# The mid-layer norm's squares: partly added by GpSimd, the rest summed by TensorE

## The diff under test

GpSimd adds the squares of part 1 to those of part 0, and then those of part 2, in place. TensorE no longer sums part by part between the banks. After the last bank it opens the sum's bank, waits for GpSimd, sums the two blocks that hold the first three parts, waits for the last square and sums part 3. That is four products a layer in place of eight.

```diff
-            "x_ready", "squares", "fox_z", ...
+            "x_ready", "squares", "added", "fox_z", ...
...
                         close_bank(ins, n)
-                        if s == 0 and g == 1:
-                            ssb = open_bank(pe, f"ss{ssn}")
-                        if s or g:
-                            squares(ssb, ssn, 2 * s + g - 1, nsqs[l])
                     free_slot(f"{l}wo{s}", f"{l}xo{2 * s + 1}")
-                close_bank(squares(ssb, ssn, 3, nsqs[l]), f"ss{ssn}")
+                b = open_bank(pe, f"ss{ssn}")
+                need(pe, "added", 2 * (l + 1))
+                for k in range(2):
+                    mm(b[:, 0:T], ones[:, :], nsqs[l][:, k, :], start=k == 0, stop=False)
+                need(pe, "squares", 4 * ssn + 4)
+                for k in range(KD - 2, KD):
+                    ins = mm(b[:, 0:T], ones[:, :], nsqs[l][:, k, :], start=False, stop=k == KD - 1)
+                close_bank(ins, f"ss{ssn}")
...
+                o = nsqs[l]
+                for g in range(1, 3):
+                    need(gp, "squares", 4 * (2 * l + 1) + g + 1)
+                    if g > 1:
+                        need(gp, "added", 2 * l + 1)
+                    nc.gpsimd.tensor_tensor(o[:, 0:2, :], o[:, 0:2, :], o[:, 2 * g:2 * g + 2, :],
+                                            ALU.add).then_inc(S["added"], 1)
+                need(gp, "added", 2 * l + 2)
```

More of the change, by code:

```diff
@@ L232, in trunk @@
             "consts", "rows_in", "x_in", "smallw_in", "vecs", "sq_ready", "std_ready", "h_ready",
-            "x_ready", "squares", "fox_z", "fox_e", "fox_l", "fox_F", "max_ready", "exp_ready", "p_ready",
+            "x_ready", "squares", "added", "fox_z", "fox_e", "fox_l", "fox_F", "max_ready", "exp_ready", "p_ready",
             "css", "cstd", "cn_ready", "sel_ready", "shift_ready", "k_ready", "tanh_ready", "masks", "amasks", "w_zero",
```

## The program it belongs to

```python
def rmsnorm(x, g):
    xf = x.astype(jnp.float32)
    y = xf * lax.rsqrt(jnp.mean(xf * xf, axis=-1, keepdims=True) + RMS_EPS)
    return (y * g.astype(jnp.float32)).astype(x.dtype)

def reference(x, ...):
    for l in range(DEPTH):                      # DEPTH = 2
        h = rmsnorm(x, g_mix[l])
        ...                                     # three token mixers and their gates
        x = x + merged @ w_out[l]
        h2 = rmsnorm(x, g_ffn[l])               # the norm in the middle
        if l % 2 == 0:
            y = swiglu(h2, ffn_w_gate[l // 2], ffn_w_up[l // 2], ffn_w_down[l // 2])
        else:
            y = moe_ffn(h2, router_w[l // 2], ...)   # top 2 of 8 experts
        x = x + y
    return rmsnorm(x, g_final)
```

## The kernel as it stood

| | |
|---|---|
| median of 3 runs | 1946.18 us (1941.5 to 1951.0) |
| the profiled execution, its own time | 1940.98 us |
| its span | 1939.2 us |
| mean granted clock of TensorE | 0.986 |
| TensorE busy | 1866.9 us (96%) |
| VectorE, ScalarE busy | 362.0 us (19%), 260.8 us (13%) |
| GpSimd busy | 49.6 us (3%), 98 instructions |
| output projection (L845) on TensorE | 56.2 us, 3% of the chain that ended last |

### Profiler output for the unedited kernel

How to read it: one execution, slowest core, us unless ns; L and a number is a source line. 1 busy time by engine, 2 the same in 40 slices (tenths; PEclk the granted TensorE clock), 3 DMA queues, 4 the chain that set the end, 5 groups by cost and what they waited for, 6 DMA issues and landing times.

```text
span 1939.2 us, 42075 instructions
## 1 busy us (share of the span) xinstructions
PE 1866.9 (96%) x19404; PEld 1228.6 (63%) x19404; DVE 362.0 (19%) x760; ACT 260.8 (13%) x514; POOL 49.6 (3%) x98
## 2 busy tenths in 40 slices
PE   6999999999999999999799999999999999999996
PEld 5788878788887778878535445353454535445354
DVE  1355133100001555232310101001010010100102
ACT  1324111100001333120100000100001000100001
POOL 3000200000000001100000000000000000000000
PEclk9999999999999999999799999999999999999998
DMA  6432212443434332221989999999999999999970
GB/s 189 148 130 88 89 45 87 175 172 131 171 112 132 120 108 88 89 84 48 380 335 369 363 366 416 354 373 357 356 399 369 376 357 364 387 370 389 353 267 23
DMA packets 122838, 462.08 MB, mean 238 GB/s; under 512 B 9566, under 2 KB 20496, under 8 KB 106288
## 3 DMA queue, kind: packets, MB, share of 16 engines
q1 hardware_dynamic: 122672, 459.46, 62.8%
HBM read 458.39 MB, written 1.05 MB: 237 GB/s over the span
## 4 chain that ended last, share of the span: by engine, by line
PE 96%; DVE 2%; ACT 1%; DMA 1%; issue 1%; SPq 0%; DVEq 0%; ACTq 0%
PE bank L1002 30%; PE bank L383 25%; PE bank L1028 15%; PE bank L885 4%; PE bank L675 3%; PE bank L845 3%; PE bank L958 2%; PE bank L716 2%; PE bank L832 1%; PE bank L967 1%; PE bank L1013 1%; PE bank L422 1%; PE bank L369 1%; DMA slot<-in_ffn_w_gate 0%; PE bank L759 0%
## 5 line engine op out<-in xcount | busy, mean ns | idle before, releaser
L1002 PE MATMUL bank<-slot,xg 128*32 128x512 f32 (+1 forms) x6144 | 582.1, 539 | 0.0
L383 PE MATMUL bank<-h,slot 128*128 128x256 f32 x2176 | 486.5, 383 | 7.5 <-ACT rel L1454 5.3
L383 PEld LDWEIGHTS bank<-h,slot 128*128 128x128 f32 x2176 | 414.0, 192 | 70.0 <-issue 13.7
L1002 PEld LDWEIGHTS bank<-slot,xg 128*32 128x32 f32 x6144 | 198.4, 110 | 371.0 <-issue 368.9
L1028 PE MATMUL bank<-slot,aT 128*32 128x256 f32 x5376 | 293.4, 379 | 0.0
L1028 PEld LDWEIGHTS bank<-slot,aT 128*32 128x32 f32 x5376 | 173.4, 110 | 115.0 <-issue 2.7
L2125 DVE TENSOR_TENSOR av<-gs,bank 128x512 f32<-128x512 f32 (+1 forms) x48 | 29.8, 621 | 618.2 <-PE bank L1002 618.2
L885 PE MATMUL bank<-hid,slot 128*128 128x256 f32 x352 | 77.0, 379 | 0.9 <-DVE hid L1992 0.9
L885 PEld LDWEIGHTS bank<-hid,slot 128*128 128x128 f32 x352 | 66.9, 190 | 10.2 <-issue 1.2
L1593 ACT ACTIVATE gs<-bank 128x512 f32<-128x512 f32 (+1 forms) x48 | 25.2, 543 | 284.6 <-PE bank L1002 284.5
L1599 ACT ACTIVATE aT<-bank 128x512 f32<-128x512 f32 (+1 forms) x48 | 23.2, 544 | 288.9 <-PE bank L1013 288.9
(11 more groups left out here) (400 smaller groups left out, 1190.3 us busy)
## 6 DMA issues: line engine op xcount, KB each, us to landing
slot<-in_moe_w_gate SPq DMA_DIRECT2D x32, 2048.0 KB, 11.6
slot<-in_moe_w_up SPq DMA_DIRECT2D x32, 2048.0 KB, 15.5
slot<-in_moe_w_down SPq DMA_DIRECT2D x32, 2048.0 KB, 10.6
slot<-in_moe_w_gate SPq DMA_DIRECT2D x32, 1536.0 KB, 7.7
slot<-in_moe_w_up SPq DMA_DIRECT2D x32, 1536.0 KB, 11.6
slot<-in_moe_w_down SPq DMA_DIRECT2D x32, 1536.0 KB, 8.5
slot<-in_w_in SPq DMA_DIRECT2D x20, 2048.0 KB, 8.2
slot<-in_ffn_w_gate SPq DMA_DIRECT2D x5, 2048.0 KB, 7.8
```

Of the source, the lines that this page charges most:

```text
L383: ins = mm(o, w[:, k, c:c + n], rhs[:, k, :], start=k == 0, stop=k == nk - 1)
L1002: ins = mm(banks[b0 + g][32 * p:32 * p + 32, 0:width], xg[:, k, 32 * g:32 * g + 32], w[:, kk, p * width:(p + 1) * width], start=k == 0, st ...
```

## Timing with the edit

The kernel needs nearly the same time, 0.41% less.

The changed kernel takes 1935.21 us, the median of 15 runs (1933.68 to 1942.29); the kernel before, run beside it 15 times, takes 1944.23 us (1939.5 to 1951.0). The ratio is 0.9959, with a 95% interval of 0.9947 to 0.9970: 8.0 us less (5.8 to 10.3), where 3.4 us were forecast.

The account below looks back on a forecast made before the run. The prediction took TensorE to set the pace in each layer's output projection. From 1946.2 us it took 1.68 us in each of two layers, 3.4 us in all, for a forecast of 1943 us, range 1937 to 1950 us.

Parts of the forecast that it names:

- The products' price: Output projection of each layer: one part's sum costs TensorE 0.84 us, so two parts' sums push its end back 1.68 us.
- GpSimd off the path: During bank 3 of the output projection: GpSimd's additions, 1.32 us each, end some 4 us before the sum is needed.
- The loads of the next stage: After the output projection: they wait for the last bank or for x, and come as much earlier, 1.68 us a layer.
- The tail keeps its length: After the last bank: two products replace part 2's sum and two follow the last square, so its length stays the same.
- What goes is 1.68 us in each of two layers, 3.4 us in all: Output projections of both layers: the whole saving is the sums of parts 0 and 1 ahead of the last bank's end.
- The starting point: Whole kernel: the saving was taken off 1946.2 us for the kernel before, whose three times differed by 9.5 us.
- The forecast's other side: Expert stage, put at 60% of the time: half a per cent more after a poorer start gives about 1949 us.

Follow-up runs that it names:

- layer 1 alone: The change made in layer 1 only, with layer 0 as in the kernel before: 1940.32 us, ratio 0.9989 to the kernel before.

## Afterwards

### Why the forecast had the direction and missed the size

**The main cause.** The gain of 8.0 us hangs on the four float32 products a layer that TensorE no longer makes between the banks. With the same number of products put back in their places, on other data, the sum's bank opened at its old place and GpSimd's additions kept, the kernel took 1942.81 us beside 1942.76 us of the kernel before (ratio 1.0004, 0.9993 to 1.0015). With the sums left out and no GpSimd work it gained 5.2 us (0.9973, 0.9961 to 0.9985). 3.4 us of the gain are the products' own time. The other 4.6 us came indirectly: in the traces as less time at the lower level of TensorE's clock and as moved stops of its instruction stream, and why the clock was better on average isn't settled.

**The products' price: right.** The forecast took 0.84 us for one part's sum, two parts a layer off the path, 1.68 us. The traces show projection and norm at 32.88 us before and 31.20 after in layer 0, 37.91 and 36.19 in layer 1: 1.68 and 1.72. With four more products a layer they were 34.61 and 39.64.

**GpSimd off the path: right.** It was forecast at 1.32 us an addition, done some 4 us early. An addition took 1.27 us, and the second ended 4.0 us before TensorE read its result. The loads of the next stage came sooner, as forecast: the first was issued at 345.90 us, not 347.80.

**The tail keeps its length: right.** TensorE is idle 0.58 us ahead of the last sum in both kernels, and from the last addition to x to the square root it is 2.78 us before and 2.77 after.

**"What goes is 1.68 us in each of two layers, 3.4 us in all": the step that failed.** It added up the stages of the change and put the effect on every other stage at nothing, where the runs show 8.0 us gone and 4.6 us of them outside the sum. Two traces stage by stage (1939.2 and 1932.2 us) differ by 7.0 us, of which 3.40 lie in those stages. Of the rest:

- 1.53 us, the last scatter. TensorE stopped for 1.21 us after 37 of its 48 matmuls, until 1.3 us after a packet of the instruction queue had landed. With the products' instructions gone the scatter ran through. With 32 idle instructions in place of those gone, and no work, it stopped after 37 again and the stage was 1.33 us longer. So the program's length moves such stops. It also made a new one of 0.45 us in layer 1, in a stage that took 0.81 us longer; that one vanished when the padding stood ahead of it. Net, the code's place gives some 0.7 us between these two traces.
- 1.69 us, the dense mixer. Its first 5 us ran at a mean granted clock of 0.66 before and 1.00 after. In single traces, all three kernels whose layer 0 had its old length (before, products put back, layer 1 alone) had 230.7 to 230.8 us there; all seven traces in which layer 0's projection and norm took another length, shorter or longer, had 229.1 us. Five of the ten reached layer 0's projection at the same time within 1 us (317.6 to 318.6); of these, the three with the old length had the slower mixer and the two with the shorter one the faster, so it isn't only what came ahead.
- 0.93 us, router and gather, again with less time at the lower level of the clock. This one doesn't follow the change in every trace: with the two sums left out and no GpSimd work, the gather took 7.12 us, as long as before.

The clock shows in the other runs too: its mean was 0.9866 and 0.9873 in the two series of the changed kernel and 0.9843 to 0.9845 in three of the kernel before. One minus the mean clock, times the run's time, is what the lower level can take at most, as it is half the upper one: 30.4 us before (32 runs), 26.0 and 24.5 after, 4 to 6 us less. That fits the 3.9 us that neither the products nor the net effect of the code explains (8.0 - 3.4 - 0.7). Runs of the same listed clock say the same: at 0.985, 28 runs of the kernel before took 1942.1 us on average and four of the changed kernel 1939.5, which is 2.6 us less and nearer to the products' 3.4 than to 8.

**The starting point.** The forecast took 3.4 us off 1946.2 us, the median of three runs; the 15 runs beside the changed kernel had 1944.2. So 2.0 us of the distance between 1943 and 1935.2 us lie in the starting point and not in the change. Counted from 1944.2, the lower end of the range, 1937 us, stood for a gain of 7.2 us.

**The clock was named as a risk, and only as a loss.** The forecast's other side was a worse start of the expert stage at 1949 us, with that stage put at 60% of the kernel. It is 946.8 of 1939.2 us, 49%, and it didn't move (946.81 us in both traces, to 0.01); stages ahead of it and behind it gained. No way was named by which the same effects could bring a gain.

The Trainium skill, TensorE: Matmul & The Clock Gate, section "The HAM clock gate", says that the clock falls to the lower of two levels when the array has idled and that the point of the change varies from run to run. By that rule a shift of work against the clock's own steps can win or lose. The traces agree: the clock fell to 1.2 GHz behind 2.18 us of idle time ahead of the dense mixer in the kernel before, and stayed at 2.4 GHz behind 2.10 us in the changed one. The Trainium skill calls the window in which activity is watched free-running. By that alone one would expect the mean of many runs not to care for a shift; both series of the changed kernel had a higher mean clock (0.9866 and 0.9873 beside 0.9843 to 0.9845), which no run here explains.

**What stays open.** Why the changed kernel draws the better clock on average isn't shown. It isn't simply that less work gives a better clock: four more products a layer gave 0.9849, no worse than before. With the code's old length given back the lead shrank to 0.0007 and 0.0014 and the gain to 5.3 and 5.1 us, but those intervals reach to 0.9960 and 0.9961 and overlap that of the changed kernel. Whether the code's place also acts on the clock, or through stops that hide in waits, wasn't separated.

### What to carry to other kernels

Price a removed piece of work from the rows of its own stage, as here, and then widen the range for the rest of the program: in this kernel, which TensorE bounds, 3.4 us less work moved stretches of lower clock behind idle times and stops for instructions by as much again. A difference under half a per cent should be split by stage between two traces of ordinary runs before it is credited to the change, and an experiment that puts the work back, with everything else kept, says quickly whether the change is the cause at all. When removing instructions, look at idle time put down to "issue" just behind packets of the instruction queue; it can be moved by the number of instructions alone.

### What the hardware showed that was not expected

- TensorE stopped in the middle of a group of matmuls until 1.2 to 1.5 us after a packet of about 16 KB of the instruction queue had landed: six times in the last scatter, for 1.0 to 1.8 us, and four times among layer 1's matmuls of line L766, for 0.45 to 0.58 us. In the scatter of 48 matmuls the stop came after 22 with four more products a layer, after 37 or 38 with the old number of instructions, as work or as idle waits, and after 45 with the change in layer 1 alone. The scatter stands behind the exit of the loop over the experts' items (its branch 3.1 us earlier); whether that matters wasn't tested.
- Time moved with the clock ahead of the change as well: the stage up to layer 0's output projection, in which all kernels have the same instructions, took 317.6 to 324.2 us in ten traces, with a mean granted clock of 0.99 in the shortest and 0.97 and 0.98 in the two longest.
- The expert stage of about 947 us was the same within 0.03 us in nine of ten traces, whatever happened ahead of it (the tenth took 0.7 us more).
